# Attention rebuilt around pairs of heads, with shorter routing and a third of the modulation weights moved to the context's heads

**Trace summary.** The page is one execution under the profiler, slowest core; times in us unless marked ns, Lnnn a source line. Parts: engine busy times, 40 slices in busy tenths (PEclk is TensorE's granted clock), DMA queues, the critical chain, the costliest instruction groups (busy, mean ns, idle before and its releaser), DMA issues.

```text
span 1747.2 us, 18064 instructions
## 1 busy us (share of the span) xinstructions
PE 1481.7 (85%) x6820; PEld 755.6 (43%) x6820; DVE 560.8 (32%) x1398; ACT 407.9 (23%) x902; POOL 134.5 (8%) x196
## 2 busy tenths in 40 slices
PE   3889867888799769998998499999999859978982
PEld 0334326777555444433334254445555434323330
DVE  0412115666534740000000630125673551110103
ACT  1110005656521101110100312555541200000001
POOL 2000000000010030000000410001112020000004
PEclk9899989999999769999999699999999969998996
DMA  9456769800010489979999411100113389999994
GB/s 383 186 204 263 278 258 393 330 2 1 1 63 37 158 325 354 388 279 391 370 389 352 156 66 48 49 0 1 49 49 122 137 311 358 346 394 400 392 354 156
DMA packets 131861, 384.21 MB, mean 220 GB/s; under 512 B 5000, under 2 KB 5176, under 8 KB 125504
## 3 DMA queue, kind: packets, MB, share of 16 engines
q1 hardware_dynamic: 111712, 311.78, 47.4%
q0 software_dynamic: 11712, 40.88, 6.3%
q10 hardware_dynamic: 8352, 30.41, 4.4%
HBM read 322.67 MB, written 60.38 MB: 219 GB/s over the span
## 4 chain that ended last, share of the span: by engine, by line
PE 67%; DMA 11%; DVE 8%; ACT 5%; issue 4%; SPq 4%; POOL 1%; POOLq 0%; ACTq 0%; DVEq 0%
PE bank L697 27%; PE bank L771 21%; SPq L453 3%; DMA arena<-in_moe_w_down 3%; PE bank L908 3%; DMA arena<-in_ada_w 3%; PE bank L1040 3%; PE bank L849 2%; ACT arena L1263 2%; DMA arena<-in_moe_w_up 2%; PE bank L691 1%; PE bank L1055 1%; DVE arena L1694 1%; PE bank L752 1%; DVE arena L1701 1%
## 5 line engine op out<-in xcount | busy, mean ns | idle before, releaser
L697 PE MATMUL bank<-arena 128*128 128x512 f32 (+3 forms) x1952 | 596.5, 455 | 20.9 <-ACT arena L1115 9.9
L771 PE MATMUL bank<-arena 128*32 128x512 f32 (+2 forms) x2160 | 501.2, 612 | 42.0 <-DMA arena<-in_moe_w_up 11.9
L697 PEld LDWEIGHTS bank<-arena 128*128 128x128 f32 (+1 forms) x1952 | 311.2, 193 | 270.4 <-issue 254.8
L771 PEld LDWEIGHTS bank<-arena 128*32 128x32 f32 (+2 forms) x2160 | 184.9, 141 | 339.8 <-issue 336.0
L908 PE MATMUL bank<-arena 64*128 64x128 f32 (+1 forms) x512 | 53.4, 339 | 59.3 <-ACT arena L1268 36.8
L1161 ACT ACTIVATE arena<-bank 128x512 f32<-128x512 f32 x23 | 13.8, 599 | 314.7 <-PE bank L771 314.7
L849 PE MATMUL bank<-arena 128*32 128x512 f32 x384 | 53.7, 685 | 32.2 <-DMA arena<-in_ada_w 32.2
L1569 DVE COPY arena<-bank 128x512 f32<-128x512 f32 x25 | 17.3, 692 | 177.3 <-PE bank L752 177.2
L1694 DVE TENSOR_REDUCE arena<-bank 128x1 f32<-128x384 f32 (+1 forms) x96 | 48.9, 510 | 75.1 <-PE bank L908 74.6
L1591 DVE TENSOR_TENSOR arena<-arena,bank 128x512 f32<-128x512 f32 x23 | 15.9, 690 | 175.3 <-PE bank L771 175.3
L1107 ACT ACTIVATE arena<-arena 128x1024 f32<-128x1024 f32 x26 | 27.5, 1059 | 188.7 <-DVE arena L1414 131.6
(11 more groups left out here) (229 smaller groups left out, 1311.3 us busy)
## 6 DMA issues: line engine op xcount, KB each, us to landing
arena<-in_moe_w_gate SPq DMA_DIRECT2D x32, 2048.0 KB, 18.6
arena<-in_moe_w_up SPq DMA_DIRECT2D x32, 2048.0 KB, 19.3
arena<-in_moe_w_down SPq DMA_DIRECT2D x32, 2048.0 KB, 19.6
arena<-in_ada_w SPq DMA_DIRECT2D x24, 2048.0 KB, 7.8
xbuf<-arena SPq DMA_DIRECT2D x1, 14336.0 KB, 39.1
ybuf<-arena SPq DMA_DIRECT2D x1, 14336.0 KB, 74.4
ybuf<-arena ACTq DMA_DIRECT2D x25, 512.0 KB, 6.8
arena<-in_gla_w_in SPq DMA_DIRECT2D x6, 2048.0 KB, 12.2
```

The source lines that it names most:

```text
L697: mm = nc.tensor.matmul(bank, lhsT(k), rhs(k), start=(k == 0), stop=(k == n - 1))
L771: mm = nc.tensor.matmul(bank[at:at + width, :], lhsT(k, at, at + width), rhs(who, k), start=(k == 0), stop=(k == n - 1), skip_group_check= ...
```

**Timings so far.**

| | us |
|---|---|
| median of 3 runs | 1748.95 (1747.82 to 1750.5) |
| profiled execution, its own time | 1748.99 |
| its span in the trace | 1747.2 |
| TensorE matmul busy | 1481.7 (85%) |
| TensorE weight load busy | 755.6 (43%) |
| VectorE busy | 560.8 (32%) |
| ScalarE busy | 407.9 (23%) |
| GpSimd busy | 134.5 (8%) |
| L908 scores, TensorE busy | 53.4 |
| L1694 maxima of scores, 96 of them | 48.9 |
| L1248 copies of turned probabilities, 96 | 42.0 |

**Computes.**

```python
mod_l = silu_c @ ada_w[i] + ada_b[i]          # the same for the context with silu_cc; six rows of 1024 a layer

# layer 0, for each block of 128 latent queries; the context's queries see the context alone
s_win = einsum('bqkgd,bskd->bkgqs', qb, kb) * scale     # own block and its neighbours, |distance| <= 128
s_win = where(valid, s_win, -inf)
s_cx = einsum('bqkgd,bckd->bkgqc', qb, k_c) * scale     # 256 context keys
p = softmax(concatenate([s_win, s_cx, sink_col]))[..., :-1]
o = einsum('bkgqs,bskd->bqkgd', p, values)
y = o.reshape(B, S, q_dim) @ w_o

# router, in both layers
sel = (scores + router_b).reshape(N, N_GROUPS, EXPERTS_PER_GROUP)
group_score = top_k(sel, 2)[0].sum(-1)
grp = argmax(group_score, axis=-1)
_, local = top_k(take(sel, grp), 2)
```

**Modification.** Five things are done together.

- Scores: the pairs alternate between banks 0, 1 and banks 2, 3 for the near and the context's keys, and the neighbours' scores of both heads share bank 4. The next pair's scores wait for the exponentials of the pair before the last, and for the read of the neighbours' scores.
- Values: V is now the stationary operand, 64 columns of it for each head, and the two heads of a pair write the two halves of the partitions of bank 7. The output is thereby already turned: the twelve half-tile turnings and their copies ahead of `w_o` go, and `w_o` is reordered on the host. The reciprocals of the sums are taken by GpSimd, spread by two matmuls for each four heads, and copied beside the probabilities; one VectorE multiplication for four heads writes the output.
- The sink joins the maximum on VectorE, sums are no longer added on VectorE, and the two barriers between attention and the output product go.
- Pieces 16 to 23 of `ada_w` leave the qkv products. They are multiplied with every second pair of the context's heads (`WITH_PAIR`), loaded into slots 0 and 5, and stored after attention.
- Routing: the pairwise comparisons among four are done in one operation on a 4x4 square instead of three rounds of three, in both layers. The copy of the first expert block's second half stands ahead of the table of extra blocks.

```diff
-        prob, probT = r.take(2, 640), r.take(2, 640)
+        probT = r.take(4, 768)
+        late = region(R0 + 3072, R0 + 5120)
...
-        o_tok = region(hT0, R0).take(NT, D)
         oT = qT
-        wo_tmp = r.take(512)
+        wo_tmp = kT[:, 0, 0:512]
...
-        for j in range(16, 24):
-            put(("ada", j), 1 if j % 2 == 0 else 2)
-        WITH = [[4 + m] if m < 12 else [16, 17] if m == 12 else [22, 23] if m == 17 else [5 + m] for m in range(3 * NT)]
-        assert [j for js in WITH for j in js] == list(range(4, 24))
+        LATE = list(range(16, 24))
+        WITH = [[4 + m] if m < 12 else [] for m in range(3 * NT)]
+        WITH_PAIR = {NL * HEADS // 2 + 1 + 2 * n: j for n, j in enumerate(LATE)}
...
                 sp.dma_start(buf.rearrange("(b p) n -> p b n", p=P),
                              rows[:, 0:1, :].to_broadcast([P, NBLK, D])).then_inc(zeroed, 16)
...
+            for j in LATE[2:]:
+                sp.wait_ge(ada_partial, j - 1)
+                load(("ada", j), ada_rows(j), piece(place["ada", j][0]))
...
-            experts(0, {0: [(qkv_product, 3 * NT)], 1: [(wo_product[0], 2 * NT)], 2: [(wo_product[0], 2 * NT)],
+            experts(0, {0: [(ada_partial, LATE[-2] + 1)], 1: [(wo_product[0], 2 * NT)], 2: [(wo_product[0], 2 * NT)],
...
+            store_mods((0, 1, 2, 3))
...
             barrier(pool)
-            barrier(pool)
+            load_bias(4)
+            load_bias(5)
+            for g in range(NT * HEADS // HQ):
+                sv = att[:, g % 2]
+                den = sv[:, 32:32 + HQ]
+                pool.wait_ge(sinkexp_ready, g + 1)
+                pool.wait_ge(near_probs, HQ * (g + 1))
+                step(nc.gpsimd.tensor_tensor(den, den, sv[:, 16:16 + HQ], ALU.add))
+                if g * HQ // HEADS < NL:
+                    pool.wait_ge(edge_probs, HQ * (g + 1))
+                    step(nc.gpsimd.tensor_tensor(den, den, sv[:, 24:24 + HQ], ALU.add))
+                step(nc.gpsimd.tensor_tensor(den, den, C("negone").to_broadcast([P, HQ]), ALU.pow))
+                if g >= 1:
+                    pool.wait_ge(spread_recip, 2 * g)
+                nc.gpsimd.tensor_copy(recip, den.unsqueeze(2).to_broadcast([P, HQ, HD])).then_inc(recip_ready, 1)
...
             row_loads("ffn0")
+            store_mods((4, 5))
...
-                for t in range(T):
-                    if l == 1:
+                if l == 1:
+                    for t in range(T):
                         pe.wait_ge(og_ready, NL * (GH - 1) + t + 1)
-                    turn_tile(f"wo{l}", src[:, t], t)
-                if l == 1:
+                        turn_tile("wo1", src[:, t], t)
...
                 wo = [wide_panel(wait_panel(pe, (f"wo{l}", n))) for n in range(2)]
                 for t in range(T + 2):
                     if t < T:
-                        pe.wait_ge(hT_copied, TURN[f"wo{l}"] + t + 1)
+                        if l == 0:
+                            pe.wait_ge(o_ready, HEADS // HQ * (t + 1))
+                        else:
+                            pe.wait_ge(hT_copied, TURN["wo1"] + t + 1)
                         for n in range(2):
                             m = 2 * t + n
+                            if l == 0 and m in (0, 2):
+                                pe.wait_ge(mods_added, 5 + m // 2)
+                            if l == 0 and m == 1:
+                                pe.wait_ge(pa_copied, NT * HEADS + 2)
                             if m >= 3:
                                 pe.wait_ge(wo_added[l], m - 2)
...
+            PAIRS = NT * HEADS // 2
+            U = 2 * PAIRS
+            def pair_at(p):
+                t, i = divmod(p, HEADS // 2)
+                return t, i // 4, i % 4
+            def scores(p):
+                t, n, c = pair_at(p)
+                if p >= 2:
+                    pe.wait_ge(near_probs, 2 * p - 2)
+                if p >= 1 and t < NL:
+                    pe.wait_ge(edges_read, 2 * p)
+                def part(par, bank, at, c0, c1):
+                    rows = slice(64 * par, 64 * par + 64)
+                    return nc.tensor.matmul(ps[bank][:, at:at + c1 - c0], qT[rows, n * 4 + c, t * P:(t + 1) * P],
+                                            kT[rows, n, c0:c1], start=True, stop=True)
+                near = [2 * (p % 2) + par for par in range(2)]
+                if t == NL or t == NL + 1:
                     for par in range(2):
...
+                        part(par, near[par], 0, SEQ, SEQ + CTX).then_inc(scores_done[par], 1)
+                    return
+                sides = [o for o in (t - 1, t + 1) if 0 <= o < NL]
+                edge = part(0, 4, 0, sides[0] * P, (sides[0] + 1) * P)
+                part(1, near[1], P, SEQ, SEQ + CTX)
+                if len(sides) == 2:
+                    edge = part(0, 4, P, sides[1] * P, (sides[1] + 1) * P)
+                edge.then_inc(edges_written, 1)
+                part(0, near[0], 0, t * P, (t + 1) * P)
+                part(1, near[1], 0, t * P, (t + 1) * P)
+                part(0, near[0], P, SEQ, SEQ + CTX).then_inc(scores_done[0], 1)
+                pe.wait_ge(edges_written, p + 1)
+                last = part(1, 4, 256, sides[0] * P, (sides[0] + 1) * P)
+                if len(sides) == 2:
+                    last = part(1, 4, 256 + P, sides[1] * P, (sides[1] + 1) * P)
+                last.then_inc(scores_done[1], 1)
...
             def turn_probs(u):
                 t = u // HEADS
-                pe.wait_ge(probs_ready, u + 1)
                 if u >= 1:
                     pe.wait_ge(pa_copied, u)
-                for c in range(3 if t < NL else 2):
-                    mm = nc.tensor.transpose(ps[4][:, c * P:(c + 1) * P], prob[:, u % 4, c * P:(c + 1) * P], ident)
+                if reciprocals_with(u) is not None:
+                    g, x = reciprocals_with(u)
+                    pe.wait_ge(recip_ready, g + 1)
+                    at = near_blocks(u) * P
+                    nc.tensor.matmul(ps[5][:, at:at + P], recip[:, 2 * x:2 * x + 2].rearrange("p a b -> p (a b)"), ident,
+                                     start=True, stop=True).then_inc(spread_recip, 1)
+                if u >= U:
+                    return
+                pe.wait_ge(near_probs, u + 1)
+                for c in range(near_blocks(u)):
+                    mm = nc.tensor.transpose(ps[5][:, c * P:(c + 1) * P], prob[:, u % 4, c * P:(c + 1) * P], ident)
                 mm.then_inc(pa_turned, 1)
                 if t < NL:
+                    pe.wait_ge(edge_probs, u + 1)
                     if u >= 1:
...
-                        mm = nc.tensor.transpose(ps[5][:, c * P:(c + 1) * P], prob[:, u % 4, (3 + c) * P:(4 + c) * P], ident)
+                        mm = nc.tensor.transpose(ps[6][:, c * P:(c + 1) * P], prob[:, u % 4, (3 + c) * P:(4 + c) * P], ident)
                     mm.then_inc(pb_turned, 1)
-            def values(u):
-                t, h = divmod(u, HEADS)
-                hh = u // HQ
+            def values(p):
+                t, n, c = pair_at(p)
                 if t < NL:
-                    keys = [t, NL, NL + 1] + ([t - 1, t + 1] if 0 < t < NL - 1 else [t + 1 if t == 0 else t - 1])
-                    pe.wait_ge(pb_copied, u + 1)
+                    keys = [t, NL, NL + 1] + [o for o in (t - 1, t + 1) if 0 <= o < NL]
+                    at_of = [0, P, 2 * P, 4 * P, 5 * P]
+                    pe.wait_ge(pb_copied, 2 * p + 2)
                 else:
                     keys = [NL, NL + 1]
-                pe.wait_ge(pa_copied, u + 1)
-                if h % HQ == 0 and hh >= 2:
-                    pe.wait_ge(o_ready, hh - 1)
-                product(ps[6 + hh % 2][:, (h % HQ) * P:(h % HQ + 1) * P],
-                        lambda b: probT[:, u % 2, b * P:(b + 1) * P],
-                        lambda b: V[:, keys[b], (h // 8) * P:(h // 8 + 1) * P], len(keys)).then_inc(pv_done, 1)
-            for u in range(U + 3):
-                if u < U and u % 2 == 0:
-                    scores(u)
-                if 2 <= u < U + 2:
-                    turn_probs(u - 2)
-                if u >= 3:
-                    values(u - 3)
-            barrier(pe)
-            out_project(0, o_tok, oT, NT)
+                    at_of = [0, P]
+                pe.wait_ge(pa_copied, 2 * p + 2)
+                if p % 2 == 0 and p >= 2:
+                    pe.wait_ge(o_ready, p // 2)
+                for b, key in enumerate(keys):
+                    for par in range(2):
+                        mm = nc.tensor.matmul(ps[7][64 * par:64 * par + 64, (p % 2) * P:(p % 2 + 1) * P],
+                                              V[:, key, (2 * n + par) * HD:(2 * n + par + 1) * HD],
+                                              probT[:, (2 * p + par) % 4, at_of[b]:at_of[b] + P],
+                                              start=(b == 0), stop=(b == len(keys) - 1), skip_group_check=True)
+                mm.then_inc(pv_done, 1)
+            for p in range(PAIRS + 2):
```

(231 more changed lines are left out.)

94 lines of the change are left out of this document (30 added, 64 removed).

**Effect.** Faster: a run takes 5.7% less time than it did.

| | before | after |
|---|---|---|
| median, us | 1749.22 (4 runs) | 1648.41 (4 runs, 1646.23 to 1656.33) |
| ratio | | 0.9426, 95% interval 0.9399 to 0.9454 |
| span of the profiled execution, us | 1747.2 | 1647.7 |
| TensorE matmul busy | 1481.7 (85%) | 1461.5 (89%) |
| VectorE, ScalarE, GpSimd busy | 560.8, 407.9, 134.5 | 525.8, 399.2, 176.3 |

The kernel became 101 us faster. TensorE lost only 20 us of busy time: four fifths of the gain is time in which it had been idle.

A forecast was written before the change was run, and what follows sets the result against it. TensorE was busiest around the change, but waits in the loop of scores, maximum and exponentials set the pace. Savings of 15, 12, 36, 0, 9 and 14 us sum to 86, giving 1663 us, range 1642 to 1686.

The forecast's parts named there:

- the start of attention: Before the first scores: eight pieces leaving the qkv stage save about 15 us, the barrier not waiting for their store 12.
- its latent pairs: Attention's 32 latent pairs: double banks break the loop and the values' time halves; 4.4 us on average instead of 5.5, 36 us.
- the three others: Context pairs no change; turning of outputs, copies and barrier 9 us off; shorter picks and early copy 14 us in two layers.
- a stretch that was expected to keep its time: The experts were forecast to keep their pace, with no change in time.
- The mis-sized step: Latent pairs: TensorE falls to about 4 us, VectorE near 3.8 about as long; 4.4 us expected on average.
- The halved values: Attention's products with the values: 1.28 us for five blocks of a head should halve, as two column halves overlap.
- if the two halves did not overlap: Milder way to slower, in the values' products: the loop stays near 5 us and the kernel takes about 1680 us.
- The context's pairs: Attention's 16 context pairs get faster but carry the eight pieces of modulation: no change.
- Turning of the outputs, its copies and the one barrier that went there: Work ahead of the first output product at 497.19: 9 us off.
- Routing: Shorter picks, estimated at 4 us a layer, and the early copy removing most of 3.87 us: together 14 us in two layers.
- The way to slower: GpSimd's sums, power and copy over 14 us for each of 24 groups: attention 336 us, kernel some 1790; slower overall 0.03.

**Why the prediction was right, and where its steps missed.**

The forecast was 1663 us, 86 us faster, with 1642 to 1686 as range; measured were 1648.41 us, 101 us faster. Direction, range and mechanism held. The sum came out 15 us short: the two largest terms, the start of attention and its latent pairs, were too small by 8 and 16 us; the three others, and a stretch that was expected to keep its time, came out 1 to 4 us worse than forecast each.

**The main cause: attention's latent pairs, 51.8 us of the 99.5 between the traces.** A pair of heads took 5.55 us and takes 3.93. Two hindrances went at once. The scores of the next pair waited until the exponentials of this one were taken; and the values' products used all columns of TensorE for each head, of which half were thrown away. In the 32 pairs TensorE's idle time fell from 37.3 to 2.0 us and its work from 140.4 to 123.9. With the loop alone closed again a latent pair took 5.12 us and the kernel 1696.0 us, 48 more; TensorE idled 37.9 us in these pairs. With the full width alone a pair took 4.72 us and the kernel 1674.3 us, 26 more; TensorE's work was 148.5 us and its idle time stayed at 2.5. With both, 5.75 us and 1719.5 us, 71 more: the latent pairs give back 58 us, all of the 51.8 and 6 more.

The forecast said 36 us, from a pair of 4.4 us that VectorE and latencies would keep above TensorE's 4. TensorE's work it had about right, 3.87 us measured as a mean, though the lines that it read did not give this number: 33.13 of 40 us are 4.6 us a pair, less 1.28 would be 3.4. The products of the values fell by less, about 1.0 us a pair, and the matmuls that spread the reciprocals came in. The mis-sized step is the 0.4 us on top, for which nothing was found: VectorE was forecast near 3.8 us a pair, about as long as TensorE, and took 2.95 as a mean over the 32 (3.50 before the change). TensorE alone sets the pace, busy 61.00 of 61.00 us in the middle tiles, at a steady 4.33 us a pair there and 3.55 in the last latent tile.

**The halved values.** The forecast took half of the 1.28 us a head. In the pairs of the middle tiles twenty matmuls of 64 columns take 1.25 us and twenty of 128 columns 2.23, a factor of 1.78; the busy time of all of them is 49.4 against 86.9 us. The forecast also named what it would cost if the two halves did not overlap, about 1680 us; with the full width alone 1674.3 were measured. The Trainium skill, TensorE: Matmul & The Clock Gate, part 3 on packing small matmuls, has products in different column groups run side by side in the array; this trace agrees.

**The start of attention.** The forecast took 15 us for the eight pieces and 12 for the barrier's wait. Both traces give 35.5. From the end of the stage's last product to the first scores lay 15.5 us before and 1.95 after: the barrier's wait was worth 13.6. The eight pieces' TensorE work is 8 x 1.85 = 14.8 us, but the stage also waited for the loads of two of them, which the forecast left out. The timeline of the kernel before shows it:

```profile
187.74 1.92 PE L849 MATMUL bank<-arena 128*32 128x512 f32 x16 [0.67 <-DMA arena<-in_ada_w]
193.99 3.12 PE L849 MATMUL bank<-arena 128*32 128x512 f32 x16 [4.32 <-DMA arena<-in_ada_w]
```

TensorE stood idle 5.0 us for them, and the piece behind the wait took 3.12 us instead of 1.85. With the pieces gone these waits are gone too. The four terms add up to 34.7 of the 35.5.

With the pieces back beside qkv but stored behind the barrier, the first scores started 20.8 us later (245.8 against 225.0); storing ahead of the barrier cost 15.6 us more (261.5), and 3.6 us in the pairs behind, where the granted clock was 0.85 of full speed instead of 0.96.

**The context's pairs.** The forecast said no change, as they get faster but carry the pieces. From their first scores to the end of their last values they took 51.1 us before and 55.2 after, so they became 4 us slower. The stretch up to the output product took 55.6 us with the pieces and 46.0 without them: they cost 9.6 us. That is less than their 14.8 us of TensorE work: without them a ring through GpSimd (sum, a power of 1.02 us, a copy of 0.41 us, for each four heads) sets 2.53 us a pair, so a third of the pieces' work seems to fall into time in which TensorE would idle there. So the move as a whole brought 29 us by the medians (1677.6 against 1648.4), and by the traces 20.8 + 15.6 + 3.6 - 9.6 = 30.4.

**Turning of the outputs, its copies and the one barrier that went there.** Forecast 9 us, measured 7.4: between the end of the last values' product and the output product lay 7.86 us before (489.33 to 497.19) and 0.42 after (406.06 to 406.48).

**Routing.** Forecast 4 us a layer for the comparisons and most of 3.87 us for the early copy, 14 us in both layers. Measured: 4.5 us in each layer from the output product to the ranks, and 2.9 and 1.2 from there to the first experts' product, 13.1 together. No experiment took these apart. In the chain the last tile's routing is 19 VectorE operations in 4.2 us where 33 in 6.8 us stood, so 2.6 of the 4.5 us are seen there; whether the rest comes from the tiles ahead of it is not shown. The issue time of 3.87 us ahead of the first experts' product is 0.20 now, but the load ahead of it took 7.90 us instead of 7.21.

**What came back.** Between the first experts' product and the output product of layer 1 the kernel lost 4.3 us again. 3.0 of them lie in the last matmuls of the heads of the gated linear attention, whose code is the same: 4.7 us before (from 1312.18) and 7.7 after (from 1215.34). TensorE's granted clock was lower there, and two matmul instructions that had taken 0.43 us together took 0.85 (first the kernel before, then the kernel after):

```profile
1312.88 0.43 PE bank L1082 x2
```

```profile
1216.56 0.85 PE bank L1165 x2
```

The stretch in the kernel after:

```profile
1213.00:1228.00 15.00, 13.21 (x58) 10.11 (x56) 2.48 (x7) 3.26 (x11) 2.97 (x8) 0.72 0.00 0
```

Its granted clock is 0.72; before, the same stretch had 0.85. From one output product to the other the kernels with one edit took 818.5 to 823.9 us and the kernel after 824.0, so this scatters by some 5 us from kernel to kernel; why the clock fell here was not found out.

**The way to slower** that was feared, GpSimd's sums and powers at over 14 us for each four heads, did not come: the three or four operations take 1.8 us in all (1010 ns the power, 398 the copy, 203 each sum). They show only where nothing else is longer, in the context's pairs without the pieces.

**What to carry to other kernels.**

When one engine is busy 80% in a stage and the chain of waits passes through three engines for every step, there are two prices to take off: the loop (a second set of banks) and the busy engine's work. Count for each step what the busiest engine must do, by tile, and count the others after the change and not before it. Here the new loop ran at TensorE's work with the other two engines busy 76 to 83% of the time. While the loop is closed, do not expect it to hide added work of an engine that the loop itself passes through: here the two costs nearly added up. Work moved beside another engine's chain is free only as far as that chain leaves the engine idle, so price it in its new place too; and look for what waits for the store of its result, which here was worth about as much as the place of the work itself.

**What the runs showed of the hardware.**

- Products of 64 columns whose outputs lie in different halves of the partitions overlap: 20 end in 1.25 us, against 2.23 us for 20 of 128 columns, though one takes 273 and 275 ns. Their weight loads take 136 instead of 192 ns.
- GpSimd's power of 128 x 4 elements takes 1010 ns, five times an addition of the same size (203 ns).
- A stretch of 17 us with TensorE nearly idle (2.05 us busy, granted clock 0.67) is followed by 41 us at a mean of 0.85, where the same work without that stretch ran at 0.96.
